# Attention steps in pairs, prompt groups first, and one logarithm and exponential for two groups

## The chip, the cores and the metric

The kernel runs on one Trainium2 chip, on all 8 cores at once. Each core works on its own request group (one sample sequence and two prompts) with the same weights; no core sends anything to another. The time is the device time of the slowest core, in microseconds (us), median of several executions.

Engines in what follows: PE is TensorE, DVE is VectorE, ACT is ScalarE, POOL is GpSimd, SP is SyncE. PSUM has 8 banks of 128 x 512 fp32.

## What is computed

One layer of a diffusion backbone. For each core: 1024 sample tokens and 512 prompt tokens (two prompts of 256), 1024 channels.

```python
shift1, scale1, gate1, shift2, scale2, gate2 = ada_modulation(cond, w_ada, b_ada)
h = rmsnorm(x, n1) * (1 + scale1) + shift1
xf, q, k, v = split(h @ w_in)          # 256 | 768 | 768 | 768
q, k = rmsnorm per 64 channels, rope (sample only)
# 6 heads, two score maps each, sample keys = own 1024 + 512 cached
s = einsum(q, k) * 64 ** -0.5 ; p = softmax(s)
a = p[:, :, 0] - lam * p[:, :, 1]
o = rmsnorm(a @ v, subg) * (1 - lam_init)
mix = concat(fourier_mix(xf), o) @ w_out
x = x + gate1 * mix
h2 = rmsnorm(x, n2) * (1 + scale2) + shift2
x = x + gate2 * conv_glu(h2)           # 2816 hidden channels, 3-tap convolution
```

Outputs are x for both kinds of tokens and the prompts' new keys and values.

## The kernel before, in words

Five programs are written out by hand, one per engine, and joined by semaphores; every engine runs its instructions in the order written. Three stages follow one another: projections, attention, feed-forward. The change is in the attention stage alone.

**Groups and tiles.** Attention is cut into 18 groups (list `groups`): for each of 6 heads a sample group ("s", queries 0 to 511) and behind it a prompt group ("p", both prompts), then for each head a second sample group (queries 512 to 1023). A sample group has 12 tiles of 128 keys, a prompt group 2. Together that is NA = 156 tiles (list `aun`), and one step of the stage handles tile t:

- PE `scores(t)` (L707, L708): two matmuls with 64 rows each, side by side, for the two score maps of a head, into a pair of PSUM banks. There are two such pairs, banks 0-1 and 2-3, used in turn. So scores(t) waits until the exponential of tile t-2 is done (`h.wait_ge(e_ok, t - 1)`).
- ACT L1018: one exponential of the 128 x 1024 scores into one of 8 buffers E.
- PE `weighted_values(u)` (L728): 8 matmuls of 128 x 129 with a tile of values (129th column: the softmax sum), added up in banks 4 to 6 over the tiles of a group.

**End of a group.** DVE `evict` copies banks 4, 5 and 6 out (L1221, L1223, L1225) and takes reciprocals (L1227); the first weighted_values of the next group waits for each copy. DVE `combine` (L1233, L1235, L1238 four times) forms a = p0 - lam p1. POOL squares it (L1475), DVE `sum_of_squares` (L1244, L1247) adds up, ACT `rstd_of_group` takes logarithm and exponential of four numbers per row (L987, L989), DVE `scaled` (L1252, L1254) normalises, PE `transposes` (L685) turns it over in bank 7, and DVE `to_mix` (L1259) reads bank 7.

**Visitors of bank 7.** Bank 7 is shared, one user after another (list `b7_users`): the 17 transposes, 16 `ada_quarter`s (L658: 16 narrow matmuls, read by L1264 on DVE), 8 `out_proj`s of the prompt block (L668: 8 matmuls in three parts of 3, 3 and 2, read by `residual` L1275) and one `sumsq2_all` (L677). A user waits, in `bank7_free`, until DVE has read what the user before it left there.

**Order of the work.** Before the change a small planner decides at which step what is placed: `av_at` gives each step its weighted_values, normally tile t-2 in step t, none in the step after a group's end (DVE is copying) and two in a later step. `ada_step`, `tr_step`, `op_parts` and `ss_parts` give the visitors a step each, so that no two meet. DVE's order comes from `fin_order`, a list of (key, what, number) sorted by key, where the key is meant as a time in steps: "ev" evict, "w" combine, "ss" sum of squares, "on" scaled, "mix" to_mix, "ada" the modulation, "x1" residual, "h2" a chunk of the second norm. POOL's order comes from `pool_order` in the same way. ACT does L987 and L989 for group g behind the exponential of tile `ln_at[g]`.

**Behind the stage** PE does out_proj_unit(1, m) for the first sample block (L775); it starts after the transposes of group 16, and from m = 3 on it waits for `residual` of three units earlier, which stands in DVE's order behind evict, combine and to_mix of the last groups.

Of the kernel before, what the change touches and what calls it, by code (L numbers as in the profile page):

```python
# [24 lines left out]
def build_nc():  # L25
# [31 lines left out]
    with es:  # L57
# [98 lines left out]
        rs = [carve(oS + i * 128 + 96, [128, 4]) for i in range(2)]  # L156
        tsc = [carve(oS + i * 128 + 112, [128, 4]) for i in range(2)]
# [7 lines left out]
        wa1 = [carve(R0 + o_, [128, 8, 256], BF16) for o_ in (113024, 117120, 104736, 108832)]  # L165
# [127 lines left out]
        for hh in range(H):  # L293
            groups.append(("s", hh, 0))
            groups.append(("p", hh, 1024))
# [8 lines left out]
        NA = len(aun)  # L304
        pairs = [(0, 1), (2, 3)]

        av_at = []
        end_step = [0] * NG
        u_next = 0
        while u_next < NA:  # L310
            t = len(av_at)
            here = []
            while u_next < NA and u_next <= t - 2 and len(here) < (2 if t - u_next > 2 else 1):
                gi, ti, first, last = aun[u_next]
                if first and gi > 0 and t < end_step[gi - 1] + 2:
                    break
                if last:
                    end_step[gi] = t
                here.append(u_next)
                u_next += 1  # L320
            assert u_next >= min(t, NA) - NE + 2
            av_at.append(here)
        NSTEP = len(av_at)
        LN_AFTER, TR_AFTER = 8, 11
        ln_at = [min(end_step[g] + LN_AFTER, NA - 1) for g in range(NG)]

        no_av = [t for t in range(3, NSTEP) if len(av_at[t]) == 0]
        two_av = [t for t in range(3, NSTEP) if len(av_at[t]) == 2]
        p_last = [g for g in range(NG) if groups[g][0] == "p"][-1]
        q0_last = [g for g in range(NG) if groups[g][2] == 0][-1]  # L330
        ada_step = sorted(no_av[:9] + ln_at[:2] + ln_at[2:9:2] + [ln_at[7]])[:16]
        assert len(set(ada_step)) == 16
        taken = list(ada_step)
        tr_step = [0] * NG
        for g in range(p_last + 1):
            t = end_step[g] + TR_AFTER
            while t in two_av or any(abs(t - u) < 2 for u in taken):
                t += 1
            tr_step[g] = t
            taken.append(t)  # L340
        op_parts = []
        g, t = p_last + 1, tr_step[p_last] + 2
        while g < NG - 1 or len(op_parts) < 9:
            if t in two_av:
                t += 1
            elif g < NG - 1 and t >= end_step[g] + TR_AFTER:
                tr_step[g] = t
                g, t = g + 1, t + 2
            elif len(op_parts) < 9:
                parts = [u for u in range(t, t + 5) if u not in two_av][:3]  # L350
                op_parts.append(parts)
                t = parts[2] + (4 if len(op_parts) == 8 else 2)
            else:
                t += 1
        op_parts, ss_parts = op_parts[:8], op_parts[8]
        b7_users = [u for t_, u in sorted(
            [(ada_step[n], ("ada", n)) for n in range(16)] + [(tr_step[g], ("tr", g)) for g in range(NG - 1)]
            + [(op_parts[j][0], ("op", j)) for j in range(8)] + [(ss_parts[0], ("ss", 0))])]
        tr_step[NG - 1] = -1
        b7_users.append(("tr", NG - 1))  # L360
        b7_before = {b7_users[i]: b7_users[i - 1] for i in range(1, len(b7_users))}
# [1297 lines left out]
```

## Time and profile before

| what | value |
|---|---|
| device time, median of 3 runs | 768.44 us (765.54 to 782.89) |
| device time of the profiled execution | 766.26 us |
| its span on the slowest core (core 0) | 765.2 us |
| spans of the 8 cores | 760.0 to 765.2 us |
| PE busy | 691.3 us (90%) |
| DVE busy | 382.6 us (50%) |
| ACT busy | 357.0 us (47%) |
| exponentials of the attention stage | 156, from 196.5 to 379.9 us |

Busy time is a share of the whole span. The attention stage is the stretch from 196 to 380 us; in it ACT, not PE, is the engine that is busy nearly throughout. In a timeline a row is the start in us, the duration in us, the engine, the line, the operation with what it writes and reads, and how many instructions are merged; square brackets hold how long the engine sat idle before it and who released it.

### The profile page before, as it was taken

Reading aid. Unit: us, or ns where it says so; the run is one execution under the profiler, and the core shown is the slowest. Engines: PE = TensorE matmul, PEld = TensorE weight load, DVE = VectorE, ACT = ScalarE, POOL = GpSimd, SP = SyncE. Lnnn points to the kernel's source line nnn. Section 1 sums busy time; section 2 is a strip of 40 time slices with the busy share of each in tenths; the row PEclk is TensorE's granted clock in tenths of the full one; section 3 lists DMA queues with packets and bytes.
Section 4 is the critical chain, followed back from the end, with each engine's and each line's share of the span. In section 5 each row is a group of like instructions: output and inputs, shape, how many; then the busy total and the mean of one; then the engine's idle time right before and its main releaser. Section 6 shows DMA issues by size and latency. Waiting matters only on the chain.

```text
span 765.2 us, 13221 instructions; the slowest of 8 cores (760.0 to 765.2 us)
## 1 busy us (share of the span) xinstructions
PE 691.3 (90%) x4522; PEld 343.6 (45%) x4522; DVE 382.6 (50%) x682; ACT 357.0 (47%) x466; POOL 128.5 (17%) x178
## 2 busy tenths in 40 slices
PE   1339799999798998999799999999999999999998
PEld 0124354454465665555444444444444444444443
DVE  0342836566357767444676755555555555211111
ACT  2327546556888899888825533333233333000000
POOL 6001225356222213010013001110011000000000
PEclk9859999999989999999999999999999999999999
DMA  8999813812595619600009903322333122311111
GB/s 236 158 203 211 171 44 60 202 48 92 88 157 93 111 27 177 128 3 1 1 2 159 158 1 55 51 38 52 55 56 56 34 43 39 82 66 55 53 59 55
DMA packets 29600, 64.64 MB, mean 84 GB/s; under 512 B 5344, under 2 KB 12896, under 8 KB 28384
## 3 DMA queue, kind: packets, MB, share of 16 engines
q0 software_dynamic: 20640, 50.34, 37.2%
q1 hardware_dynamic: 8896, 13.46, 5.2%
q8 instruction: 39, 0.64, 0.4%
q14 instruction: 25, 0.20, 0.1%
HBM read 93.15 MB, written 9.44 MB: 134 GB/s over the span
## 4 chain that ended last, share of the span: by engine, by line
PE 75%; DVE 9%; DMA 5%; issue 5%; ACT 4%; POOL 1%; DVEq 0%; another core or an unknown queue 0%; ACTq 0%; POOLq 0%
PE ps_all L864 15%; PE ps_all L815 14%; PE ps_all L826 14%; PE ps_all L510 8%; PE ps_all L728 7%; DMA arena<-w_ada 5%; PE ps_all L707 4%; PE ps_all L612 3%; ACT arena L1018 2%; PE ps_all L775 2%; PE ps_all L668 2%; DVE arena L1290 2%; PE ps_all L610 1%; DVE arena L1238 1%; PE ps_all L519 1%
## 5 line engine op out<-in xcount | busy, mean ns | idle before, releaser
L1018 ACT ACTIVATE arena<-ps_all 128x1024 bf16<-128x1024 f32 x156 | 151.2, 1026 | 20.1 <-PE ps_all L708 19.5
L864 PE MATMUL ps_all<-arena 128*128 128x512 bf16 x528 | 114.1, 379 | 0.0
L826 PE MATMUL ps_all<-arena 128*128 128x512 bf16 x504 | 112.4, 379 | 0.8 <-DVE arena L1361 0.8
L815 PE MATMUL ps_all<-arena 128*128 128x512 bf16 x504 | 112.4, 379 | 0.7 <-DVE arena L1303 0.7
L728 PE MATMUL ps_all<-arena 128*128 128x129 bf16 x1248 | 97.3, 223 | 2.7 <-issue 1.4
L728 PEld LDWEIGHTS ps_all<-arena 128*128 128x128 bf16 x1248 | 72.2, 98 | 35.3 <-issue 34.5
L510 PE MATMUL ps_all<-arena 128*128 128x512 bf16 x336 | 82.6, 391 | 5.1 <-DVE arena L1124 3.8
L864 PEld LDWEIGHTS ps_all<-arena 128*128 128x128 bf16 x528 | 51.6, 98 | 62.4 <-issue 0.3
L826 PEld LDWEIGHTS ps_all<-arena 128*128 128x128 bf16 x504 | 49.3, 98 | 60.5 <-issue 1.2
L815 PEld LDWEIGHTS ps_all<-arena 128*128 128x128 bf16 x504 | 49.3, 98 | 60.4 <-issue 1.2
L1071 ACT ACTIVATE arena<-arena 128x1536 f32<-128x1536 f32 (+1 forms) x22 | 31.3, 1424 | 84.4 <-DVE arena L1364 75.6
L707 PE MATMUL ps_all<-arena 64*128 64x512 bf16 (+1 forms) x168 | 60.9, 374 | 6.8 <-ACT arena L1018 5.6
L1375 DVE SCALAR_TENSOR_TENSOR arena<-ps_all,mods,arena 128x512 f32<-128x512 f32 x24 | 18.0, 751 | 93.6 <-PE ps_all L864 93.6
L708 PE MATMUL ps_all<-arena 64*128 64x512 bf16 (+1 forms) x168 | 61.4, 377 | 0.0
L1368 DVE TENSOR_TENSOR arena<-arena,ps_all 128x512 bf16<-128x512 f32 x63 | 39.6, 683 | 37.2 <-ACT arena L1071 37.2
L1357 DVE SCALAR_TENSOR_TENSOR arena<-ps_all,vec,arena 128x1023 f32<-128x1023 f32 x22 | 28.2, 1282 | 58.6 <-ACT arena L1068 55.9
L510 PEld LDWEIGHTS ps_all<-arena 128*128 128x128 bf16 x336 | 33.2, 100 | 46.1 <-issue 11.8
L1063 ACT ACTIVATE arena<-ps_all,vec 128x1024 f32<-128x1024 f32 x22 | 26.5, 1203 | 48.5 <-PE ps_all L815 48.5
L1160 DVE SCALAR_TENSOR_TENSOR arena<-ps_all,vec,arena 128x512 f32<-128x512 f32 (+1 forms) x36 | 26.9, 748 | 29.0 <-ACT arena L934 27.5
L1481 POOL DMA_DIRECT2D arena<-w_gate x19 | 10.4, 547 | 161.8 <-PE ps_all L826 153.4
L925 ACT ACTIVATE arena<-ps_all 128x512 bf16<-128x512 f32 x36 | 21.5, 597 | 33.6 <-PE ps_all L510 33.1
L1475 POOL TENSOR_TENSOR arena<-arena 128x512 f32<-128x512 f32 x18 | 19.0, 1056 | 106.2 <-DVE arena L1238 106.2
(155 smaller groups left out, 802.0 us busy)
## 6 DMA issues: line engine op xcount, KB each, us to landing
arena<-w_ada POOLq DMA_DIRECT2D x24, 512.0 KB, 8.2
arena<-xT POOLq DMA_DIRECT2D x3, 2048.0 KB, 12.3
yT<-arena SPq DMA_DIRECT2D x24, 256.0 KB, 2.1
arena<-w_gate POOLq DMA_DIRECT2D x22, 256.0 KB, 3.9
arena<-w_up POOLq DMA_DIRECT2D x22, 256.0 KB, 4.6
arena<-w_down POOLq DMA_DIRECT2D x8, 704.0 KB, 7.9
arena<-xT POOLq DMA_DIRECT2D x8, 512.0 KB, 34.6
arena<-w_in POOLq DMA_DIRECT2D x3, 1024.0 KB, 36.9
```

The lines of the kernel that those rows point to most:

```text
L510: ins = h.matmul(bank(pj_banks[u % 4]), win_slots[g][:, k, mc * 128:(mc + 1) * 128], hT[:, k, b * 512:(b + 1) * 512], start=(k == 0), stop ...
L707: h.matmul(bank(pr[0], n, c0), kt[0:64, :], q[0:64, :], start=True, stop=True)
L708: ins = h.matmul(bank(pr[1], n, c0), kt[64:128, :], q[64:128, :], start=True, stop=True)
L728: ins = h.matmul(o_region(r), E[:, r // 4, qb * 128:(qb + 1) * 128], v_tile(g, ti, qb), start=first and r % 3 == 0, stop=last, skip_group_ ...
L815: ins = h.matmul(bank(ffn_bank(f, b)), wg(f)[:, k, :], hT[:, k, b * 512:(b + 1) * 512], start=(k == 0), stop=(k == 7))
L826: ins = h.matmul(bank(ffn_bank(f, 3 + b)), wu(f)[:, k, :], hT[:, k, b * 512:(b + 1) * 512], start=(k == 0), stop=(k == 7))
L864: ins = h.matmul(bank(down_bank(j)), wd[d_][:, f, :], uT[:, f, b * 512:(b + 1) * 512], start=(f == 0), stop=(f == NFC - 1))
L1018: h.activation(out=E.rearrange("p c n -> p (c n)"), in_=ps_all[:, pr[0] * 512: pr[0] * 512 + 1024], func=AF.Exp, scale=0.125).then_inc(e_o ...
L1071: h.activation(out=t1[:, 0:cols], in_=t1[:, 0:cols], func=AF.Silu).then_inc(si_ok, 1)
L1160: h.scalar_tensor_tensor(out=dst, in0=src_, scalar=gcol, in1=ln_r[v % 2], op0=ALU.mult, op1=ALU.mult).then_inc(qn_ok, 1)
L1357: h.scalar_tensor_tensor(out=t1[:, 1:1024], in0=gs[:, 0:1023], scalar=w0, in1=t1[:, 1:1024], op0=ALU.mult, op1=ALU.add).then_inc(cv_ok, 1)
L1368: h.tensor_tensor(out=uT[:, f, b * 512:(b + 1) * 512], in0=t1[:, b * 512:(b + 1) * 512], in1=bank(ffn_bank(f, 3 + b)), op=ALU.mult).then_i ...
```

## The change

- Scores of two steps in a row. The loop of PE goes over 78 pairs p: scores(2p), scores(2p+1), a first slot for visitors (p, 0), weighted_values(2p-2) and (2p-1), a second slot (p, 1). No pair leaves out its weighted_values at a group's end. PSUM banks, and the waits inside `scores` and `weighted_values`, are as before.
- Prompt groups lead: for each head "p" comes before "s". Groups end at pairs `p_end` = 1, 7, 8, 14, 15, 21, 22, 28, 29, 35, 36, 42, 48, 54, 60, 66, 72, 78.
- For the five sample groups 1, 3, 5, 7 and 9 ACT takes one logarithm and one exponential together with the prompt group behind (`rstd_of_two_groups`, on a strided view of both groups' numbers), instead of two and two.
- The visitors have slots written out as tables. The first slot is taken in pairs right behind a group's end (`handover`), else the second. At (7, 1), (13, 1), (14, 1), ... stand transposes, at (8, 0), (9, 0), (10, 1), (15, 0), ... ada_quarters, from (43, 1) on three pairs in a row per out_proj, and at (49, 0), (55, 0), (61, 0), (67, 0), (73, 0) transposes.
- The keys of `fin_order` and `pool_order` are now in pairs. Where a prompt group ends one pair behind a sample group, both evicts come before both combines.
- POOL issues the first two loads of w_ada earlier, into the other two of the four slots.

```diff
-            groups.append(("s", hh, 0))
             groups.append(("p", hh, 1024))
+            groups.append(("s", hh, 0))
...
+        p_end = [max(u for u in range(NA) if aun[u][0] == g) // 2 + 1 for g in range(NG)]
+        handover = set(p + 1 for p in p_end)
+        with_next = [g % 2 == 1 and g < p_last for g in range(NG)]
+        ln_at = [-1 if with_next[g] else min(2 * p_end[g] + 8, NA - 1) for g in range(NG)]
+        def slot(p):
+            return (p, 0 if p in handover else 1)
+        ada_at = [slot(p) for p in (5, 8, 9, 10, 15, 16, 17, 18, 22, 23, 24, 25, 29, 30, 31, 32)]
+        tr_at = [slot(p_end[g] + 6) for g in range(q0_last)] + [(49, 0), (55, 0), (61, 0), (67, 0), (73, 0), (78, 1)]
+        op_at = [[(p, 1 if p == first else slot(p)[1]) for p in (first, first + 1, first + 2)]
+                 for first in (43, 46, 49, 52, 55, 58, 61, 64)]
+        ss_at = [(69, 1), (70, 1), (71, 1)]
+        def done(at):
+            return at[0] + (0.9 if at[1] else 0.4)
+        def combine_key(g):
+            return p_end[g] + (1.57 if p_end[g] + 1 in p_end else 0.6)
+        fin_order = sorted([(p_end[g] + 0.55, "ev", g) for g in range(NG)]
+                           + [(combine_key(g), "w", g) for g in range(NG)]
+                           + [(p_end[g] + 3.3, "ss", g) for g in range(NG - 1)]
+                           + [(p_end[g + with_next[g]] + 4.75, "on", g) for g in range(NG - 1)]
+                           + [(done(tr_at[g]), "mix", g) for g in range(NG - 1)]
+                           + [(done(ada_at[n]), "ada", n) for n in range(16)]
+                           + [(done(ada_at[15]) + 0.05, "g2", 0)]
+                           + [(done(op_at[j][2]), "x1", j) for j in range(8)]
+                           + [(ss_at[2][0] + 1.7 + 0.8 * k, "h2", k) for k in range(8)])
...
+            for p in range(NP + 1):
+                if p < NP:
+                    scores(2 * p)
+                    scores(2 * p + 1)
+                visitors((p, 0))
+                if p > 0:
+                    weighted_values(2 * p - 2)
+                    weighted_values(2 * p - 1)
+                visitors((p, 1))
...
+            def rstd_of_two_groups(g):
+                h.wait_ge(f_vv, g + 1)
+                h.activation(out=rs2, in_=vv2, func=AF.Ln, scale=1.0 / 128, bias=epsc[:]).then_inc(f_ln, 2)
+                h.wait_ge(f_ln, g + 1)
+                h.activation(out=rs2, in_=rs2, func=AF.Exp, scale=-0.5).then_inc(f_rs, 2)
...
-                    if t == op_parts[j][2] + 3:
+                    if t == 2 * op_at[j][2][0] + 4:
                         square_x1(0, j)
```

The order on PE where a group of the second half ends. Before, around steps 108 to 112 (group 13 ends at step 110): 707 and 708 are the scores, 728 weighted_values, 668 a part of out_proj.

```order
L707 MATMUL ps_all<-arena 128x512
L708 MATMUL ps_all<-arena 128x512
L728 MATMUL ps_all<-arena 128x129 x8
L668 MATMUL ps_all<-arena 128x512 x2
L707 MATMUL ps_all<-arena 128x512
L708 MATMUL ps_all<-arena 128x512
L707 MATMUL ps_all<-arena 128x512
L708 MATMUL ps_all<-arena 128x512
L728 MATMUL ps_all<-arena 128x129 x16
```

Now, pairs 48 and 49 (group 12 ends in pair 48): 684 and 685 are the scores, 705 weighted_values, 645 out_proj, 662 the transposes.

```order
L705 MATMUL ps_all<-arena 128x129 x16
L645 MATMUL ps_all<-arena 128x512 x2
L684 MATMUL ps_all<-arena 128x512
L685 MATMUL ps_all<-arena 128x512
L684 MATMUL ps_all<-arena 128x512
L685 MATMUL ps_all<-arena 128x512
L662 MATMUL ps_all<-cbf,arena 128x128 x4
L705 MATMUL ps_all<-arena 128x129 x16
L645 MATMUL ps_all<-arena 128x512 x3
```

Both score steps stand ahead of the weighted values, no step without weighted values is left, and the transposes and the next out_proj now stand one pair behind the out_proj that ended together with the group.

The order on DVE at the same place. Before, group 13: evict (1221 to 1227), residual (1275), combine (1233 to 1238), to_mix (1259).

```order
L1221 COPY arena<-ps_all 128x387
L1223 COPY arena<-ps_all 128x387
L1225 COPY arena<-ps_all 128x258
L1227 RECIPROCAL arena<-arena 128x8
L1275 SCALAR_TENSOR_TENSOR arena<-ps_all,mods,arena 128x512
L1233 SCALAR_TENSOR_TENSOR arena<-arena,lam_t 128x4
L1235 TENSOR_TENSOR arena<-arena 128x4
L1238 SCALAR_TENSOR_TENSOR arena<-arena 128x128 x4
L1259 TENSOR_SCALAR arena<-ps_all,lam_t 128x512
```

Now, group 12: evict (1211 to 1217), combine (1223 to 1228), residual (1265), to_mix (1249).

```order
L1211 COPY arena<-ps_all 128x387
L1213 COPY arena<-ps_all 128x387
L1215 COPY arena<-ps_all 128x258
L1217 RECIPROCAL arena<-arena 128x8
L1223 SCALAR_TENSOR_TENSOR arena<-arena,lam_t 128x4
L1225 TENSOR_TENSOR arena<-arena 128x4
L1228 SCALAR_TENSOR_TENSOR arena<-arena 128x128 x4
L1265 SCALAR_TENSOR_TENSOR arena<-ps_all,mods,arena 128x512
L1249 TENSOR_SCALAR arena<-ps_all,lam_t 128x512
```

The residual, which frees bank 7, has moved behind the combine.

And DVE where a sample group (3) and a prompt group (4) end one pair apart, now: evict of 3, to_mix of 2 (1249), the modulation (1254), evict of 4, then both combines.

```order
L1211 COPY arena<-ps_all 128x387
L1213 COPY arena<-ps_all 128x387
L1215 COPY arena<-ps_all 128x258
L1217 RECIPROCAL arena<-arena 128x8
L1249 TENSOR_SCALAR arena<-ps_all,lam_t 128x512
L1254 TENSOR_TENSOR mods<-ps_all,vec 128x4
L1211 COPY arena<-ps_all 128x387
L1213 COPY arena<-ps_all 128x387
L1215 COPY arena<-ps_all 128x258
L1217 RECIPROCAL arena<-arena 128x8
L1223 SCALAR_TENSOR_TENSOR arena<-arena,lam_t 128x4
```

The combines have moved behind the second evict, and to_mix and the modulation stand between the two.

## Rows read from the trace of the kernel before

**Rows 1.** One line's instructions: the exponential of the scores, L1018.

```profile
L1018 ACT ACTIVATE arena<-ps_all x156: 1005/1023/1085, 196.5 to 378.9; 128x1024 bf16<-128x1024 f32 x156
```

**Rows 2.** Waits of ACT, 190 to 395 us: total us, times, longest.

```profile
ACT arena L1018 <- PE ps_all L708: 19.5, 39, 1.8
```

**Rows 3.** Timeline of ACT: 14 exponentials apart, and a logarithm.

```profile
286.77 1.94 ACT L1018 ACTIVATE arena<-ps_all 128x1024 bf16<-128x1024 f32 x2
...
302.30 1.94 ACT L1018 ACTIVATE arena<-ps_all 128x1024 bf16<-128x1024 f32 x2
304.13 0.30 ACT L987 ACTIVATE arena<-arena,epsc 128x4 f32<-128x4 f32 x1
```

**Rows 4.** Timeline of all engines, 304.6 to 312.6 us: one group's end.

```profile
304.66 4.77 ACT L1018 ACTIVATE arena<-ps_all 128x1024 bf16<-128x1024 f32 x5
...
305.83 0.37 PE L707 MATMUL ps_all<-arena 64*128 64x512 bf16 x1 [0.30 <-ACT arena L1018]
...
306.15 0.63 PE L728 MATMUL ps_all<-arena 128*128 128x129 bf16 x8
...
306.94 0.39 PE L707 MATMUL ps_all<-arena 64*128 64x512 bf16 x1
...
307.26 0.63 PE L728 MATMUL ps_all<-arena 128*128 128x129 bf16 x8
307.79 0.55 DVE L1221 COPY arena<-ps_all 128x387 f32<-128x387 f32 x1
307.82 0.39 PE L707 MATMUL ps_all<-arena 64*128 64x512 bf16 x1
...
309.13 0.39 PE L707 MATMUL ps_all<-arena 64*128 64x512 bf16 x1
...
309.24 0.20 DVE L1227 RECIPROCAL arena<-arena 128x8 f32<-128x8 f32 x1
309.45 1.08 PE L728 MATMUL ps_all<-arena 128*128 128x129 bf16 x16
...
309.87 1.14 DVE L1238 SCALAR_TENSOR_TENSOR arena<-arena 128x128 f32<-128x128 f32 x4
310.46 0.39 PE L707 MATMUL ps_all<-arena 64*128 64x512 bf16 x1
...
310.79 0.63 PE L728 MATMUL ps_all<-arena 128*128 128x129 bf16 x8
...
312.00 0.39 PE L707 MATMUL ps_all<-arena 64*128 64x512 bf16 x1
...
312.54 1.02 ACT L1018 ACTIVATE arena<-ps_all 128x1024 bf16<-128x1024 f32 x1 [0.51 <-PE ps_all L708]
```

**Rows 5.** Timeline of PE around an ada_quarter, 220 us.

```profile
219.96 0.63 PE L728 MATMUL ps_all<-arena 128*128 128x129 bf16 x8
...
220.90 0.39 PE L707 MATMUL ps_all<-arena 64*128 64x512 bf16 x1
```

**Rows 6.** Timeline, 341 to 344 us: a wait for bank 7.

```profile
341.45 0.75 DVE L1259 TENSOR_SCALAR arena<-ps_all,lam_t 128x512 bf16<-128x512 f32 x1
...
342.56 0.81 PE L668 MATMUL ps_all<-arena 128*128 128x512 bf16 x3 [1.09 <-DVE arena L1259]
...
343.84 1.02 ACT L1018 ACTIVATE arena<-ps_all 128x1024 bf16<-128x1024 f32 x1 [1.76 <-PE ps_all L708]
```

**Rows 7.** Timeline behind the last exponential, 379 to 392 us.

```profile
379.66 0.69 DVE L1290 TENSOR_TENSOR arena<-arena 128x512 f32<-128x512 f32 x1
...
381.11 0.69 DVE L1290 TENSOR_TENSOR arena<-arena 128x512 f32<-128x512 f32 x1
...
383.58 0.38 PE L685 MATMUL ps_all<-cbf,arena 128*128 128x128 bf16 x4 [3.98 <-DVE arena L1254]
...
391.39 0.81 PE L775 MATMUL ps_all<-arena 128*128 128x512 bf16 x3
```

**Rows 8.** Windows of one core: length; busy us of PE, PEld, DVE, ACT, POOL; PEclk; DMA share, GB/s.

```profile
385.50:386.50 1.00, 1.00 (x4) 0.34 (x3) 0.89 (x3) 0.00 (x0) 0.00 (x0) 0.50 0.00 0
```

More of the change, by code:

```diff
@@ L293, in build_nc @@
         for hh in range(H):
+            groups.append(("p", hh, 1024))
             groups.append(("s", hh, 0))
-            groups.append(("p", hh, 1024))
         for hh in range(H):
@@ L304, in build_nc @@
         NA = len(aun)
+        NP = NA // 2
         pairs = [(0, 1), (2, 3)]
[L307 to L354, printed above, removed]
@@ L355, in build_nc @@
-        op_parts, ss_parts = op_parts[:8], op_parts[8]
+        p_end = [max(u for u in range(NA) if aun[u][0] == g) // 2 + 1 for g in range(NG)]
+        p_last = max(g for g in range(NG) if groups[g][0] == "p")
+        q0_last = max(g for g in range(NG) if groups[g][2] == 0)
+        handover = set(p + 1 for p in p_end)
[3 more added lines that the diff above has]
+            return (p, 0 if p in handover else 1)
@@ L358, in build_nc @@
-            + [(op_parts[j][0], ("op", j)) for j in range(8)] + [(ss_parts[0], ("ss", 0))])]
-        tr_step[NG - 1] = -1
+            [(ada_at[n], ("ada", n)) for n in range(16)] + [(tr_at[g], ("tr", g)) for g in range(NG - 1)]
+            + [(op_at[j][0], ("op", j)) for j in range(8)] + [(ss_at[0], ("ss", 0))])]
         b7_users.append(("tr", NG - 1))
         b7_before = {b7_users[i]: b7_users[i - 1] for i in range(1, len(b7_users))}
-        ATT_STEPS = max(NSTEP, t + 1)
+        def done(at):
+            return at[0] + (0.9 if at[1] else 0.4)
@@ L381, in k_tile @@
+        pool_order = sorted([(combine_key(g) + 0.9, "sq", g) for g in range(NG)]
+                            + [(done(ada_at[n - 4]) + 0.02, "wa", n) for n in range(4, 16)]
+                            + [(done(ada_at[15]) + 0.02, "wout", 0)]
+                            + [(p_end[p_last] + 1 + f, "gux", f) for f in range(NX)])
         def k_tile(g, ti, p_):
@@ L747, in early_up, with visitors @@
                 ins.then_inc(ux_mm, 1)
-            for t in range(ATT_STEPS):
-                if t < NA:
-                    scores(t)
-                if t < NSTEP:
-                    for u in av_at[t]:
-                        weighted_values(u)
-                if t in tr_step:
-                    transposes(tr_step.index(t))
-                if t in ada_step:
-                    ada_quarter(ada_step.index(t))
-                for j in range(8):
-                    if t in op_parts[j]:
-                        out_proj(j, op_parts[j].index(t))
-                if t in ss_parts:
-                    sumsq2_all(ss_parts.index(t))
+            def visitors(at):
+                if at in tr_at:
+                    transposes(tr_at.index(at))
+                if at in ada_at:
+                    ada_quarter(ada_at.index(at))
+                for j in range(8):
+                    if at in op_at[j]:
+                        out_proj(j, op_at[j].index(at))
+                if at in ss_at:
+                    sumsq2_all(ss_at.index(at))
+            for p in range(NP + 1):
[7 more added lines that the diff above has]
+                visitors((p, 1))
             def sumsq2(i, m):
@@ L1453, in pool_program @@
             h.wait_ge(qk_ok, 24)
+            load_wa1(0)
+            load_wa1(1)
+            h.wait_ge(v_mm, 12)
+            h.wait_ge(pj_mm, NU)
             h.wait_ge(d_nv[0], 32)
@@ L1459, in pool_program @@
             h.wait_ge(kc_ok, 6)
-            for n in range(4):
-                load_wa1(n)
+            load_wa1(2)
+            load_wa1(3)
             for key, what, n in pool_order:
```

26 lines of the change are left out of this document (7 added, 19 removed).

## The prediction

> **What bounds the kernel now.** I read the source view of L1018 first: 156 exponentials, the first starting at 196.5 us and the last at 378.9 [rows 1], so 182.4 us from start to start. Then the waits of ACT: 19.5 us over 39 waits, for PE's scores [rows 2]. Two exponentials merged take 1.94 us and one alone takes 1.02, so where ACT is the bound they start 0.92 us apart [rows 3, 4]. 156 x 0.92 is 143.5. A logarithm and exponential between two of them costs 0.52: from 302.30 to 304.66 is two starts and one such pair, 2.36 - 1.84 [rows 3, 4]. So ACT bounds the attention stage, and PE's lateness is what could be won. From 286.77 to 302.30 lie 14 exponentials and two pairs of L987 and L989: 15.53 us, of which 12.9 + 1.04 is ACT's own work and 1.6 is lost [rows 3].
>
> Then the timeline of all engines, for the small delays [rows 4]:
> - exponential's start to the start of the scores that wait for its bank: 304.66 to 305.83, 1.17.
> - scores to weighted values: 305.83 to 306.15, 0.32. Weighted values to the next scores: 307.26 to 307.82, 0.56. Two tiles of values in a row: 309.45 to 310.46, 1.01, so the second adds 0.45.
> - scores to their exponential: 312.00 to 312.54, 0.54.
> - visitors: transposes 0.23 (306.15 to 306.94, less 0.56), a part of three out_proj matmuls 0.65 (310.79 to 312.00, less 0.56), a part of two by that 0.43; an ada_quarter 0.38 (219.96 to 220.90, less 0.56) [rows 5].
> - group end on DVE: weighted values start 307.26, first copy 307.79 (+0.53), reciprocals done 309.44 (+2.18), combine done 311.01 (+3.75).
>
> **The change, part by part.**
>
> *The pair itself.* Before, scores(t) wait for the exponential of t-2, and only one tile of values lies between two scores, so PE works one exponential ahead. Now two tiles of values, and every visitor, stand between scores(2p+1) and scores(2p+2), while scores(2p+1) still can't start until exponential 2p-1 has freed its bank. That closes a loop: start of exponential 2p-1, 1.17 to scores(2p+1), 0.32 and 0.45 and 0.56 to scores(2p+2), 0.54 to exponential 2p+2, 0.92 to exponential 2p+3: 3.96 us for 4 exponentials, 0.99 each against 0.92. A visitor V in the pair lengthens it by all of V, and so does what ACT does between exponentials 2p+2 and 2p+3. Two such loops interleave, one through even and one through odd pairs, so without other waits the stage takes about 39 x 3.96 = 154.4 plus half of all visitors (16 x 0.38 + 17 x 0.23 + 8 x 1.73 + 1.73 = 25.6) plus half of ACT's extras (12 pairs of L987 and L989, 6.2, and 8 squares and the block's pair, about 5.5): 154.4 + 18.7 = 173. That is 9 below 182.4, as visitors cost only half.
>
> *One logarithm for two groups.* 17 pairs in the stage become 12: 5 x 0.52 = 2.6 us of ACT less. It is in the sum above.
>
> *Bank 7.* This decides. Each visitor waits until DVE has read the one before, and DVE takes its list in order. I walked one group end of each kind; A is the start of the last weighted values of the ending group, at 0.
>
> Second half, four times (pairs 49, 55, 61, 67): out_proj ends in (48, 1), and DVE has evict (to 2.18), combine (to 3.75) and only then the residual of it (0.75, to 4.5). The transposes in (49, 0) could start at 1.8, but wait for that. The one such wait in the trace has 0.36 between the end of DVE's read (342.20) and PE's start (342.56), and 1.09 us of PE idle became 1.76 on ACT [rows 6]. So the transposes start at 4.86, and the values behind them at 5.2 and 5.6; out_proj in (49, 1) waits for to_mix until 6.5, takes 0.65, and scores(100) start at 7.2, its exponential at 7.8. ACT had exponentials 98 and 99 to do, until 3.4: it idles 4.4 us. After that the loop runs: the group needs 17.8 us from last values to last values. Of pair 67 only the first wait holds, since no out_proj follows: 16.1. Pair 43 has no transposes in the first slot; its out_proj waits for to_mix behind evict and combine until 4.86: 16.4.
>
> Sample and prompt group end one pair apart, four times with ada_quarters: the transposes stand in (14, 1), their to_mix behind evict (2.18 to 2.95), and ada_quarter in (15, 0) starts at 3.2 instead of 1.6: ACT idles 2.0. Then come the second evict and both combines (to 9.2), and ada_quarter in (17, 1) waits for the one read behind them: PE at 9.6 instead of 8.5, ACT idles 1.4 more. The cycle of 14 exponentials comes to 17.8 (17.4 the first time, 16.7 the one without ada_quarters) against 15.53 measured.
>
> Sum of the walk, from exponential 0: 15.3 to the end of group 1, 17.4 + 3 x 17.8 + 16.7 for the five cycles, 16.4 + 3 x 17.8 + 16.1 for the groups to pair 72, together 188.7.
>
> *The end.* Before, the first thing of the projection that waits for DVE's backlog is its fourth unit, at 391.39, 194.9 after exponential 0 [rows 1, 7]. Now DVE has, from the last values of pair 72: evict and combine 3.75, eight h2 chunks of 1.45 (379.66 to 381.11 [rows 7]) 11.6, to_mix twice 1.5, sum and scaling 1.9, evict and combine of group 17 again 3.4, residual 0.75: 22.9, and PE at 23.3. So 188.7 + 23.3 = 212.0 against 194.9: +17.1. PE's 3.98 us wait for the transposes [rows 7] mostly goes, as DVE starts its h2 chunks earlier against the last exponential; that is in the 23.3.
>
> *Clock.* 3.98 us of idle PE were followed by the lower clock of 1.2 GHz, granted 0.50 [rows 7, 8]; 1.09 us were not followed by it: the three matmuls behind take 0.81 as they do at 391.39 [rows 6, 7]. Bounds for the new idle stretches of 1.5 to 3 us: nothing, or some 1.7 us at each of ten ends (half of a stretch about as long as the 3.98 us that came before it). Nearest to the row is a third of them: 3 x 1, so +3 us.
>
> *Loads.* The two earlier loads of w_ada are first used at pair 5, some 11 us on; the earlier use is covered by them. Nothing either way; if the load is late, 2 us once.
>
> *After the stage* nothing changes.
>
> Own time of the profiled execution 766.3 + 17.1 + 3 = 786.4; it lies 2.2 below the median, so 788 for the median, 2.6% slower.
>
> **What speaks against.** From 307.26 to 307.82 the change from values to scores costs 0.56 where a further tile of values costs 0.45, and scores to values cost 0.32 for about 0.21 of streaming [rows 4]: some 0.2 us per pair is spent in going to and fro, which the change halves. The Trainium skill states it too: changing the tiling mode drains TensorE (TensorEngine Tiling (Array Packing), Key Properties). By that alone 78 x 0.2 = 16 us of PE time would go. But in the loop PE waits for a bank between the two scores, so that time is not on it; it counts only where PE never waits.
>
> **Rivals.**
> 1. *PE's saving decides* (faster). If the waits for bank 7 stay short and PE is the bound, ACT's 19.5 us of waits [rows 2] go for the most part, and 2.6 of logarithms, and 3 at the end: 768.4 - 25 = 743; with half of it 756. For it: the 19.5 us are real, and visitors stand in slots behind waits that are there anyway. Against: the loop of 3.96, which no visitor's place changes. It decides if PE idles less than 1 us at the group ends.
> 2. *The loop alone* (about the same). The waits for bank 7 cost PE but half of the walk, because DVE is ready earlier than it says: the walk has some 26 us of them over the 173 us, so 768.4 + 17 - 13 = 772.
> 3. *The clock falls at every group end* (slower still): 17.1 + 17 on 768.4: 803. For it: 3.98 us of idle sufficed once [rows 8]. Against: 1.09 did not.
> 4. *The change doesn't do what it says*: the scores can't run two in a row, since the second waits for its bank. It is true in my forecast as well, and has no price of its own; if exponentials of a quiet pair come 0.92 apart all the same, 11 us fall away and the time is 777.
>
> **How the numbers follow.** The slow cases (forecast 788, rival 3 at 803) have 0.43 and 0.17; rival 4's 777 and rival 2's 772 have 0.12 and 0.13, and rival 1 0.15 (of which 0.13 below 753). A measurement of this kernel tells a change of about 2%, 15 us, from none: below 753 faster, above 784 slower. That gives 0.13 faster, 0.27 same, 0.60 slower. The likeliest case's own range is 779 to 797. The range for 8 in 10 reaches down past rivals 4 and 2 to 758 and up to rival 3 with a margin, 806.
>
> **What would show each step.** Right: ACT's waits for L708 grow from 19.5 to some 40 us or more; in quiet pairs the exponentials come in twos, 0.92 and then about 1.06 apart; in pairs 49, 55 and 61 the transposes wait some 3 us for the residual and ACT idles over 4 us; from last values to last values there are about 17.8 us. The last exponential starts some 200 us after the first. Wrong: if the first slot's visitors wait under 1 us, or the whole stage stays below 180 us, bank 7 was not the point and rival 1 or 2 holds. If the clock row shows 0.50 behind most group ends, rival 3.

## The result, and the profile after

The changed kernel takes 791.37 us (median of 4 runs, 789.43 at the lowest) against 766.99 for the kernel before on the same chip: a ratio of 1.0335, 95% interval [1.0309, 1.036]. In some executions the cores of a die show a lower clock and take longer: medians are of all executions, ratios compare the undisturbed ones alone, and of e4, where half were disturbed, only the ratio is given. The profiled execution took 792.03 us, its span is 791.0.

The source view of the exponential's line in the kernel after, which answers to [rows 1]:

```profile
L1006 ACT ACTIVATE arena<-ps_all x156: 1006/1024/1042, 197.0 to 407.7; 128x1024 bf16<-128x1024 f32 x156
```

The waits of ACT and of PE in the kernel after, between 190 and 415 us (total us, times, longest), ACT's being what [rows 2] were before:

```profile
ACT arena L1006 <- PE ps_all L685: 48.9, 40, 5.7
...
PE ps_all L684 <- ACT arena L1006: 19.2, 38, 1.8
PE ps_all L662 <- DVE arena L1265: 11.4, 4, 3.0
PE ps_all L635 <- DVE mods L1254: 4.5, 4, 1.3
PE ps_all L635 <- DVE arena L1249: 4.4, 4, 1.3
PE ps_all L645 <- DVE arena L1249: 2.1, 1, 2.1
```

An exponential lasts what it lasted. From the first to the last start there are now 210.7 us instead of 182.4, and ACT's waits for scores rose from 19.5 to 48.9. The lines below the first of PE are the users of bank 7 (662 transposes, 635 ada_quarter, 645 out_proj), waiting for DVE: 22.4 us in 13 waits.

The timeline at the end of group 12, in the kernel after, where [rows 4] show one of before (1211 evict, 1228 combine, 1265 residual):

```profile
318.39 0.56 DVE L1211 COPY arena<-ps_all 128x387 f32<-128x387 f32 x1 [3.89 <-PE ps_all L705]
...
318.93 0.39 PE L684 MATMUL ps_all<-arena 64*128 64x512 bf16 x1
...
319.16 0.38 PE L684 MATMUL ps_all<-arena 64*128 64x512 bf16 x1
...
319.48 1.94 ACT L1006 ACTIVATE arena<-ps_all 128x1024 bf16<-128x1024 f32 x2 [0.47 <-PE ps_all L685]
...
320.49 1.14 DVE L1228 SCALAR_TENSOR_TENSOR arena<-arena 128x128 f32<-128x128 f32 x4
321.54 0.74 DVE L1265 SCALAR_TENSOR_TENSOR arena<-ps_all,mods,arena 128x512 f32<-128x512 f32 x1
...
322.43 0.58 PE L662 MATMUL ps_all<-cbf,arena 128*128 128x128 bf16 x4 [2.89 <-DVE arena L1265]
...
322.81 1.94 PE L705 MATMUL ps_all<-arena 128*128 128x129 bf16 x16
324.97 0.74 PE L645 MATMUL ps_all<-arena 128*128 128x512 bf16 x2 [0.22 <-issue]
...
325.64 0.39 PE L684 MATMUL ps_all<-arena 64*128 64x512 bf16 x1
...
326.19 1.02 ACT L1006 ACTIVATE arena<-ps_all 128x1024 bf16<-128x1024 f32 x1 [4.77 <-PE ps_all L685]
```

Read it from the bottom: ACT idled 4.77 us for scores(100). These stood behind out_proj, the values and the transposes, and the transposes waited 2.89 us for the residual, which DVE did last of evict, combine and residual. Windows over the same place (columns as in [rows 8]) show that the matmuls behind the wait ran at a granted clock of 0.50, 1.2 GHz; for that reason 16 matmuls of values take 1.94 us instead of 1.08:

```profile
322.00:323.00 1.00, 0.57 (x6) 0.60 (x7) 0.28 (x1) 0.00 (x0) 0.81 (x1) 0.50 0.00 0
323.00:324.00 1.00, 1.00 (x12) 1.00 (x10) 0.87 (x2) 0.00 (x0) 0.00 (x0) 0.50 0.00 0
```

A window over the whole stage, after:

```profile
197.00:408.00 211.00, 166.88 (x1942) 107.99 (x1952) 109.87 (x293) 159.49 (x191) 31.67 (x42) 0.93 0.41 70
```

And the same of the kernel before:

```profile
196.50:380.00 183.50, 168.04 (x1964) 103.95 (x1964) 105.28 (x289) 161.67 (x201) 31.83 (x42) 0.98 0.45 81
```

The mean clock is 0.93 against 0.98, and PE's busy time is nearly the same: the 27 us more are idle time of PE. That doesn't make the lower clock free. Windows of 1 us add up to some 31 us at 0.50 in this stage (eight stretches) against some 7 before (one, at 210 to 217 us), and the slower matmuls are part of the busy time. What keeps it level, in part at least, is that the instructions of a pair now overlap more: two scores in a row start 0.23 apart, and each lasts 0.39.

Where the time came in, by the first copy of each evict. The rows are DVE's timeline after, for the groups that end in pairs 7, 14, 35, 42, 48, 54, 60, 66 and 72:

```profile
214.14 0.56 DVE L1211 COPY arena<-ps_all 128x387 f32<-128x387 f32 x1 [3.03 <-PE ps_all L705]
...
232.01 0.56 DVE L1211 COPY arena<-ps_all 128x387 f32<-128x387 f32 x1 [0.57 <-PE ps_all L705]
...
285.91 0.56 DVE L1211 COPY arena<-ps_all 128x387 f32<-128x387 f32 x1 [0.57 <-PE ps_all L705]
...
300.77 0.56 DVE L1211 COPY arena<-ps_all 128x387 f32<-128x387 f32 x1 [0.57 <-PE ps_all L705]
...
337.29 0.56 DVE L1211 COPY arena<-ps_all 128x387 f32<-128x387 f32 x1 [3.62 <-PE ps_all L705]
...
356.55 0.56 DVE L1211 COPY arena<-ps_all 128x387 f32<-128x387 f32 x1 [3.99 <-PE ps_all L705]
...
376.26 0.56 DVE L1211 COPY arena<-ps_all 128x387 f32<-128x387 f32 x1 [3.89 <-PE ps_all L705]
...
394.27 0.56 DVE L1211 COPY arena<-ps_all 128x387 f32<-128x387 f32 x1 [3.25 <-PE ps_all L705]
```

The last values of a group start 0.53 ahead of its first copy ([rows 4], 307.26 and 307.79). So the prediction's walk can be laid beside the trace:

| from last values to last values | predicted | measured | difference |
|---|---|---|---|
| exponential 0 to pair 7 | 15.3 | 16.6 | +1.3 |
| pair 7 to 35, four cycles with ada_quarters | 17.4 + 3 x 17.8 = 70.8 | 71.8 | +1.0 |
| pair 35 to 42, without | 16.7 | 14.9 | -1.8 |
| pair 42 to 48 | 16.4 | 17.6 | +1.2 |
| pair 48 to 66, three groups | 53.4 | 57.9 (18.9, 19.3, 19.7) | +4.5 |
| pair 66 to 72 | 16.1 | 18.0 | +1.9 |
| pair 72 to the fourth unit's start | 23.3 | 23.2 | -0.1 |
| sum | 212.0 | 219.9 | +7.9 |

The fourth unit of the projection starts at 416.97 in the kernel after:

```profile
416.97 1.24 PE L757 MATMUL ps_all<-arena 128*128 128x512 bf16 x5
```

That is 219.9 after exponential 0, where before it was 194.9: 25.0 of the 25.8 us by which the span grew. Exponential 0 itself is 0.5 later, and what stands behind that unit takes 374.0 us (791.0 less 416.97) against 373.8 (765.2 less 391.39).

### The profile page after: what moved, and what is told of

It reads as the page before. It is cut to its first block, busy times and chain, and to the rows that moved or that the text cites. A ratio compares the mean times of both kernels' runs of the same rounds, so it can differ in the third digit from the quotient of the medians.

```text
span 791.0 us, 13143 instructions; the slowest of 8 cores (787.4 to 791.0 us)
## 1 busy us (share of the span) xinstructions
PE 686.6 (87%) x4464; PEld 348.0 (44%) x4522; DVE 385.1 (49%) x682; ACT 355.6 (45%) x456; POOL 128.6 (16%) x178
## 4 chain that ended last, share of the span: by engine, by line
PE 66%; DVE 11%; issue 8%; ACT 7%; DMA 5%; POOL 1%; DVEq 0%; ACTq 0%; another core or an unknown queue 0%; POOLq 0%
PE ps_all L846 14%; PE ps_all L797 13%; PE ps_all L808 13%; PE ps_all L487 8%; DMA arena<-w_ada 5%; PE ps_all L705 5%; ACT arena L1006 5%; PE ps_all L684 3%; PE ps_all L589 3%; DVE arena L1228 2%; DVE arena L1280 2%; PE ps_all L757 2%; PE ps_all L587 1%; DVE arena L1213 1%; PE ps_all L645 1%
## 5 line engine op out<-in xcount | busy, mean ns | idle before, releaser
L1006 ACT ACTIVATE arena<-ps_all 128x1024 bf16<-128x1024 f32 x156 | 151.6, 1022 | 50.3 <-PE ps_all L685 48.9
L705 PE MATMUL ps_all<-arena 128*128 128x129 bf16 x1248 | 91.1, 229 | 0.3 <-issue 0.2
L705 PEld LDWEIGHTS ps_all<-arena 128*128 128x128 bf16 x1248 | 77.2, 102 | 20.7 <-issue 20.3
L846 PEld LDWEIGHTS ps_all<-arena 128*128 128x128 bf16 x528 | 51.6, 98 | 62.4 <-issue 0.3
L684 PE MATMUL ps_all<-arena 64*128 64x512 bf16 (+1 forms) x168 | 57.9, 384 | 21.2 <-ACT arena L1006 19.2
L808 PEld LDWEIGHTS ps_all<-arena 128*128 128x128 bf16 x504 | 49.2, 98 | 60.5 <-issue 1.2
L797 PEld LDWEIGHTS ps_all<-arena 128*128 128x128 bf16 x504 | 49.2, 98 | 60.4 <-issue 1.2
L685 PE MATMUL ps_all<-arena 64*128 64x512 bf16 (+1 forms) x168 | 58.8, 389 | 0.0
L487 PEld LDWEIGHTS ps_all<-arena 128*128 128x128 bf16 x336 | 33.3, 101 | 45.0 <-issue 10.7
L684 PEld LDWEIGHTS ps_all<-arena 64*128 64x128 bf16 x168 | 13.4, 94 | 53.9 <-issue 49.5
## 6 DMA issues: line engine op xcount, KB each, us to landing
arena<-xT POOLq DMA_DIRECT2D x3, 2048.0 KB, 12.5
```

The source lines that it names most:

```text
L487: ins = h.matmul(bank(pj_banks[u % 4]), win_slots[g][:, k, mc * 128:(mc + 1) * 128], hT[:, k, b * 512:(b + 1) * 512], start=(k == 0), stop ...
L684: h.matmul(bank(pr[0], n, c0), kt[0:64, :], q[0:64, :], start=True, stop=True)
L685: ins = h.matmul(bank(pr[1], n, c0), kt[64:128, :], q[64:128, :], start=True, stop=True)
L705: ins = h.matmul(o_region(r), E[:, r // 4, qb * 128:(qb + 1) * 128], v_tile(g, ti, qb), start=first and r % 3 == 0, stop=last, skip_group_ ...
L797: ins = h.matmul(bank(ffn_bank(f, b)), wg(f)[:, k, :], hT[:, k, b * 512:(b + 1) * 512], start=(k == 0), stop=(k == 7))
L808: ins = h.matmul(bank(ffn_bank(f, 3 + b)), wu(f)[:, k, :], hT[:, k, b * 512:(b + 1) * 512], start=(k == 0), stop=(k == 7))
```

## The experiments

Experiments e1 to e7, e9 and e11 are edits of the changed kernel, e8 and e10 of the kernel before. "Stage" is the time from the first exponential's start to the last one's, in the profiled execution: 210.7 after, 182.4 before.

### e1: combines behind the next reads of bank 7

```diff
         def combine_key(g):
-            return p_end[g] + (1.57 if p_end[g] + 1 in p_end else 0.6)
+            return p_end[g] + (1.57 if p_end[g] + 1 in p_end else 1.45)
```

The number moves the combines of the second half, and those of the prompt groups in the first half too.

> The changed kernel with the combines of all groups but a sample group before a prompt group moved behind the next reads of bank 7 in DVE's order (key p_end + 1.45 instead of 0.6); nothing else. Theory (the waits for bank 7 behind evict and combine make the loss): the residual is read at 2.95 instead of 4.5 after the last weighted values, so the four waits of the transposes fall from some 2.9 us to 1.3, and the third ada_quarter of a cycle no longer waits; 1.6 x 4 + 1.5 + 4 x 1.3 = 13 us, up to 20 with lower-clock stretches that fall away: 771 to 779 against 791. Rival (two scores in a row are themselves the loss): at most 3 us less, 788 to 792.

Measured: 776.7 us, ratio 1.0132 [1.0108, 1.0157], stage 195.4, ACT's waits 33.5 us. The same place as above, now:

```profile
315.71 0.39 PE L662 MATMUL ps_all<-cbf,arena 128*128 128x128 bf16 x4 [1.08 <-DVE arena L1265]
...
317.53 0.59 PE L645 MATMUL ps_all<-arena 128*128 128x512 bf16 x2 [0.52 <-DVE arena L1249]
...
318.60 1.08 PE L705 MATMUL ps_all<-arena 128*128 128x129 bf16 x16
318.61 1.02 ACT L1006 ACTIVATE arena<-ps_all 128x1024 bf16<-128x1024 f32 x1 [2.33 <-PE ps_all L685]
```

A window of e1 over that place:

```profile
315.50:319.50 4.00, 3.27 (x42) 2.40 (x44) 2.16 (x8) 1.68 (x2) 1.02 (x1) 1.00 0.00 0
```

One number in DVE's table takes 14.7 us off. The transposes wait 1.08 instead of 2.89, ACT 2.33 instead of 4.77, and the clock stays at 1.00 in this place. From the copy of pair 42 to that of pair 72 the stage takes 79.5 us instead of 93.5, so 14.0 of the 15.3 us that it loses lie in the second half. The reads of bank 7 that stood behind the combine, the residual above all, were the largest cost of the change, together with the lower clock that followed the waits for them.

### e2: slots moved as well, and both combines later everywhere

```diff
-        tr_at = [slot(p_end[g] + 6) for g in range(q0_last)] + [(49, 0), ...
-        op_at = [[(p, 1 if p == first else slot(p)[1]) for p in (first, first + 1, first + 2)]
+        tr_at = [(p_end[g] + 6, 0 if p_end[g] + 6 in p_end else 1) for g in range(q0_last)] + [(49, 0), ...
+        op_at = [[(p, 0 if p in p_end else 1) for p in (first, first + 1, first + 2)]
...
-            return p_end[g] + (1.57 if p_end[g] + 1 in p_end else 0.6)
+            return p_end[g] + (2.42 if p_end[g] + 1 in p_end else 1.45)
```

With this the visitor of the pair in which a group ends stands ahead of the weighted values, so DVE can read bank 7 before the evict is due.

> As e1, and the visitors that end together with a group sit in the first slot of that pair (transposes at (7,0), (14,0) ..., the last part of out_proj at (48,0), (54,0), (60,0), (66,0)), so that DVE reads them before the evict; both combines behind the second ada_quarter's read. Theory: hardly a wait for bank 7 over 0.5 us is left, no lower clock in the stage, and what stays is the loop of 3.96 us per 4 exponentials: first to last exponential 176 to 184 us (changed kernel 210, before 182), time 752 to 768. Rival (pairs are the loss): over 780.

Measured: 768.56 us, ratio 1.0032 [1.0019, 1.0045], stage 186.5: just above what was expected of the theory, 2.5 us in the stage. ACT's and PE's waits, in e2:

```profile
ACT arena L1006 <- PE ps_all L685: 24.6, 47, 1.8
...
PE ps_all L684 <- ACT arena L1006: 19.1, 31, 1.8
...
PE ps_all L662 <- DVE arena L1249: 2.3, 5, 0.6
PE ps_all L635 <- DVE mods L1254: 1.3, 3, 0.4
```

The waits for bank 7 fell from 22.4 us to 4.9 (with out_proj's 1.3), and with them went nine tenths of the loss: 0.32% is left of 3.35%. The low clock went as well (some 7 us of it in the stage instead of 31), so e2 doesn't tell the waits from the clock that follows them. What is left of PE's waits is the loop between the two scores: 19.1 us, as in the kernel after (19.2). It didn't turn into a gain.

### e9: the slots alone

The first two lines of e2's diff, with the combines where the change put them.

> Only the slots of the transposes and out_proj move (as in e2_slots), the combines stay where the change put them. Bank 7 as a chain of readers: the transposes in pairs 49, 55 and 61 no longer wait for the residual, since it is read before the evict, but mix stands behind the combine, so the out_proj in the second slot waits some 1.5 to 2 us for it; the prompt group's combines still stand ahead of the modulation: 775 to 783, between e1 (776.7) and the change (791.4). If the combine keys alone did it and the slots nothing: 788 to 792. If the slots alone did it: 767 to 771, as e2.

Measured: 777.67 us, ratio 1.0157 [1.0135, 1.018], stage 197.0. As expected, the wait moved from the transposes to the out_proj behind them, which needs to_mix, and to_mix now stands behind the combine. PE's waits in e9:

```profile
PE ps_all L645 <- DVE arena L1249: 6.0, 3, 2.0
```

The three waits of that line, in PE's timeline of e9:

```profile
317.36 0.81 PE L645 MATMUL ps_all<-arena 128*128 128x512 bf16 x3 [2.02 <-DVE arena L1249]
...
335.58 1.44 PE L645 MATMUL ps_all<-arena 128*128 128x512 bf16 x3 [2.01 <-DVE arena L1249]
...
354.12 0.81 PE L645 MATMUL ps_all<-arena 128*128 128x512 bf16 x3 [2.01 <-DVE arena L1249]
```

e9 also shows what a fall of the clock costs. Its cores run the same program, and each has the second of these waits, 2.0 to 2.2 us long. On cores 2 and 7 a granted clock of 0.50 followed it, on the six others 1.00. First copies of the evicts of pairs 54 and 60, on core 7 and on core 0:

```profile
331.33 0.55 DVE L1211 COPY arena<-ps_all 128x387 f32<-128x387 f32 x1
...
349.88 0.55 DVE L1211 COPY arena<-ps_all 128x387 f32<-128x387 f32 x1
```

```profile
328.65 0.55 DVE L1211 COPY arena<-ps_all 128x387 f32<-128x387 f32 x1
...
346.10 0.55 DVE L1211 COPY arena<-ps_all 128x387 f32<-128x387 f32 x1
```

That is 18.55 us with the fall and 17.45 without; the other cores have 18.56 (core 2) and 17.45 to 17.47. So the fall cost 1.1 us.

In the stage, e1 is worth 15.3 us, e9 13.7, both (e2, which also moves the sample and prompt groups' combines) 24.2.

### e3: the two scores of a pair apart again

All slots, tables and merged logarithms as in the change; only the order inside a pair goes back to one tile of values between two scores.

```diff
                     scores(2 * p)
-                    scores(2 * p + 1)
                 visitors((p, 0))
                 if p > 0:
                     weighted_values(2 * p - 2)
+                if p < NP:
+                    scores(2 * p + 1)
+                if p > 0:
                     weighted_values(2 * p - 1)
```

> The changed kernel with PE's order inside a pair undone: scores(2p), first slot, weighted_values(2p-2), scores(2p+1), weighted_values(2p-1), second slot; tables and DVE's order as changed. Theory (bank 7 decides, the pair adds 0.07 us per exponential): quiet stretches at 0.92 to 0.94 us per exponential instead of 0.99, some 10 us less, but at a group's end only one exponential is in hand when PE stops, some 0.9 us more idle of ACT at each of 11 ends: 783 to 796. Rival (the pair is the loss): 775 or less.

Measured: 794.67 us, ratio 1.037 [1.0351, 1.0389], at the upper end of the expectation. Between visitors ACT now runs without gaps. Timeline of ACT, after:

```profile
285.88 10.11 ACT L1006 ACTIVATE arena<-ps_all 128x1024 bf16<-128x1024 f32 x10
```

And in e3:

```profile
293.68 5.60 ACT L1008 ACTIVATE arena<-ps_all 128x1024 bf16<-128x1024 f32 x6 [0.55 <-PE ps_all L685]
```

Start to start that is (10.11 - 1.02) / 9 = 1.01 after, and (5.60 - 1.02) / 5 = 0.92 in e3. So the loop is real. But e3 as a whole isn't faster: with the scores apart, PE has the second scores still ahead of it when a visitor waits, and ACT's waits are 49.6 us against 48.9. Two scores in a row cost a little in quiet stretches and give it back at the waits. That reading isn't shown by itself: e3 also has more of the low clock, some 41 us in the stage against 31.

### e6: e2 with the scores apart

> The kernel of e2 with PE's order inside a pair undone (scores, values, scores, values). With the waits for bank 7 gone, this shows what two scores in a row cost or bring by themselves. Theory of the loop: quiet exponentials come every 0.92 instead of 0.99 us, but each visitor costs more, and the first values of a group come 1.1 us earlier and wait for the evict: between 3 us less and 5 us more than e2, 765 to 774. Rival (two scores in a row bring PE 0.2 us per pair, which the order undone loses): 10 us or more above e2, 778 up.

Measured: 767.09 us, ratio 1.0021 [1.001, 1.0033]; ACT's waits are 23.6 us, and PE's for exponentials 8.1 instead of 19.1. It lies 0.1% from e2: with the waits for bank 7 gone too, two scores in a row neither win nor lose anything to speak of.

### e4: no merged logarithms

```diff
-        with_next = [g % 2 == 1 and g < p_last for g in range(NG)]
+        with_next = [False for g in range(NG)]
```

> The changed kernel with a logarithm and an exponential for every group alone (17 pairs of small ACT instructions in the stage instead of 12). Theory: 5 x 0.52 = 2.6 us more where ACT or the loop through it is the bound, so 791 to 795. Rival (the sample group's results come late because they wait for the prompt group's): less than 790.

Measured: ratio 1.0406 [1.0353, 1.0459], that is 0.7% or 5.4 us more than the change's own ratio, with intervals that overlap. It is above the 791 to 795 that were expected (1.0406 times 767 is 798). The stage is 216.5 us against 210.7, and ACT's waits for scores are 51.1 instead of 48.9. The stage of e4 also holds some 37 us of the low clock against 31. The merged logarithm is worth something between 1 and 10 us; the 2.6 predicted lie within, and are not shown closer than that.

### e5 and e7: ACT's small work behind an odd exponential

In e5 (e2 with this) the logarithm, the squares and the sumsq block's pair stand one exponential later, outside the loop between even and odd.

```diff
-        ln_at = [-1 if with_next[g] else min(2 * p_end[g] + 8, NA - 1) for g in range(NG)]
+        ln_at = [-1 if with_next[g] else min(2 * p_end[g] + 9, NA - 1) for g in range(NG)]
...
-                    if t == 2 * op_at[j][2][0] + 4:
+                    if t == 2 * op_at[j][2][0] + 3:
...
-                if t == 2 * ss_at[2][0] + 2:
+                if t == 2 * ss_at[2][0] + 3:
```

> The kernel of e2 with ACT's small work (logarithm and exponential of groups and of the block, squares) behind odd exponentials instead of even ones. Theory of the loop: between exponentials 2p and 2p+1 such work lengthens the loop by all of itself, between 2p+1 and 2p+2 it fills time in which ACT waits for scores anyway; some 11 us of such work, of which half was on the loop: 3 to 6 us less than e2, 762 to 766 against 768.6. Rival (ACT's sum is what counts, wherever its work stands): the same as e2 within 1 us.

Measured: 765.74 us, ratio 1.001 [0.9999, 1.0021], stage 182.8. That is 2 to 3 us less than e2, somewhat short of the expectation; PE's waits for exponentials fall from 19.1 to 11.2. About 1 us of it may be the clock: e2 has one more fall in the stage (372 to 375 us), which e5 hasn't. In e7 the scores stand apart as in e6:

> e5 and e6 together: order inside a pair undone, small work of ACT behind odd exponentials. Theory: without the loop it makes no difference behind which exponential the small work stands, so the same as e6 within 1.5 us. Rival: it gains here as much as in e5.

Measured: 769.48 us, ratio 1.0056 [1.0038, 1.0073]: 2.4 us slower than e6 where no difference was expected. Its transposes wait 4.1 us for `scaled` (e5 1.9), as that gets its numbers one exponential later. Whether that is the whole of the 2.4 us was not tried.

### e8 and e10: the same lesson in the kernel before

e8 moves every combine of the kernel before one step later:

```diff
-                           + [(end_step[g] + 0.6, "w", g) for g in range(NG)]
+                           + [(end_step[g] + 1.6, "w", g) for g in range(NG)]
```

> The kernel before with one number changed: the combine's key in DVE's order is a group's end plus 1.6 steps instead of 0.6, so that reads of bank 7 in the step behind a group's end come first. Theory: the 1.76 us wait of ACT near 343 us and the waits of ada_quarters for DVE's reads (2.3 us) shrink: 2 to 5 us less than before, 761 to 764 against 765.3. Rival (those waits are covered elsewhere): within 1 us of before.

Measured: 763.75 us, ratio 0.9975 [0.9961, 0.9988], stage 178.6, ACT's waits 16.2 us against 19.5: within the 761 to 764 expected. What is left at the end of the stage is the wait of the transposes of [rows 7], 3.8 us in e8. e10 is e8 with four of the eight h2 chunks taken out of DVE's list and put behind the residuals of the projection:

```diff
-                           + [(ss_parts[2] + 3.5 + 1.5 * k, "h2", k) for k in range(8)])
+                           + [(ss_parts[2] + 3.5 + 1.5 * k, "h2", k) for k in range(4)])
...
+                if m % 2 == 0:
+                    norm2_chunk(0, 4 + m // 2)
```

> The kernel before with the combines one step later (e8, 763.7) and four of the eight chunks of the second norm moved behind the residuals of the projection that follows the stage. If DVE's list of chunks is what PE waits for behind the last exponential: PE's 3.98 us wait for the transposes shrinks to under 1 us and no low clock follows it, 757 to 761. If the chunks only move the wait to the units behind (POOL or DVE late there): 762 to 765.

Measured: 758.77 us, ratio 0.9907 [0.9885, 0.9929], within the 757 to 761 expected. Timeline of e10, where [rows 7] are of before:

```profile
376.99 1.02 ACT L1018 ACTIVATE arena<-ps_all 128x1024 bf16<-128x1024 f32 x1
...
378.51 0.38 PE L685 MATMUL ps_all<-cbf,arena 128*128 128x128 bf16 x4 [0.84 <-DVE arena L1254]
...
384.64 1.89 PE L775 MATMUL ps_all<-arena 128*128 128x512 bf16 x8
```

A window of e10 over it, where [rows 8] are of before:

```profile
378.50:389.00 10.50, 10.16 (x55) 4.92 (x57) 9.37 (x21) 2.28 (x5) 1.04 (x1) 1.00 0.01 2
```

The wait is 0.84 us instead of 3.98, the matmuls behind it run at full clock, and the fourth unit starts 7.7 us behind the last exponential's start (384.64 less 376.99) instead of the 12.5 of before (391.39 less 378.9 [rows 1, 7]). That is the fastest kernel of this study, faster than both the one before and the changed one.

### e11: the same move in e5

> The same move of four chunks in the changed kernel with all mended orders (e5, 765.7). If the tail's DVE backlog still sets when the fourth unit starts: 761 to 764, 2 to 5 below e5. If it is already covered: 765 to 766.

Measured: 763.22 us, ratio 0.9968 [0.9953, 0.9984]: 2.5 us off e5, at the near end of what was expected. With every order mended, the paired form beats the kernel before by 0.3% and stays 4.5 us behind e10.

## Why the prediction was right, and where it was off

- **Direction and time.** 788 was predicted with 758 to 806 as the range, 791.4 measured; 2.6% slower was predicted, 3.4% measured. The own time of the profiled execution was put at 786.4 and was 792.0.
- **The loop of the pair**, 0.99 per exponential: 1.01 measured over ten quiet ones. e3 confirms it, with 0.92 as soon as the scores stand apart. PE's wait between the two scores (19.2 us in 38 waits) is that loop. Rival 4 (777) is out.
- **The switch between scores and values.** The Trainium skill's drain at a change of tiling mode (TensorEngine Tiling (Array Packing), Key Properties) agrees with the rows: two scores in a row start 0.23 apart (318.93, 319.16), and values start 0.32 behind scores [rows 4]. But what that spares PE is not on the path. e6 goes to and fro twice as often as e2 and takes no longer (767.09 and 768.56 us).
- **Bank 7 decides.** In pair 49 the transposes were to wait until 4.86 from the start of the last values; they start at 322.43, and 317.86 + 4.86 is 322.72. ACT was to idle 4.4 and did 4.77. The out_proj of that pair was to wait for to_mix; in the trace the slower values last longer than that wait would have. e1 and e9 take the waits for bank 7 away in part, e2 all but 4.9 of 22.4 us, and nine tenths of the loss go. Rivals 1 and 2 rested on short waits, and are out. Rival 1 would also need a gain once the waits are gone; e2 shows none.
- **The sample and prompt groups' cycles**: 17.8 predicted (17.4 for the first), 17.9 to 18.0 measured. The cycle without ada_quarters was put at 16.7 and took 14.9: PE's timeline from 286 to 297 us has no wait for DVE, and the walk had charged one. The first stretch took 1.3 more than the walk; one of the falls of the clock (199 to 202 us) is in it. These two nearly cancel, which is luck.
- **The clock** is the term that was mis-sized: 3 us were taken, within bounds of 0 to 17. The prediction let a third of ten group ends pay 1 us each. On core 0, the slowest, all five ends of the second half (pairs 43, 49, 55, 61, 67) are followed by a granted clock of 0.50, and so are three further places. What a fall costs is seen between cores. From the copy of pair 42 to that of pair 48 core 0, with a fall, takes 17.62 us (the rows above), and core 1, without one, 16.18:

```profile
300.14 0.56 DVE L1211 COPY arena<-ps_all 128x387 f32<-128x387 f32 x1 [0.57 <-PE ps_all L705]
...
316.32 0.56 DVE L1211 COPY arena<-ps_all 128x387 f32<-128x387 f32 x1 [3.68 <-PE ps_all L705]
```

The six others, without a fall, take 16.2 as well. From pair 48 to 54 core 0 takes 18.9, and cores 2 and 4, which have no fall there, 18.0. With e9's 1.1 that is 0.9 to 1.4 us a fall, so an estimate of some 5 to 6 us for the five, against the 3 taken; the five groups together overran the walk by 7.6. Without a fall the walk is near: 16.2 for 16.4, 18.0 for 17.8. From pair 60 to 66 (19.7) the low clock lasts from 359 to 366 us, twice as long as elsewhere. The remaining 2 us or so aren't assigned. The row that the prediction leaned on (1.09 us idle, no fall) wasn't near the new waits of 2.1 to 3.0 us. Rival 3 named the right mechanism, but with ten ends at 1.7 us: in the second half its sign, 0.50 behind most group ends, came true at about two thirds of that price, in the first half it hardly did. 25.0 us at the fourth unit lie between 17.1 + 3 and 17.1 + 17.
- **One logarithm for two groups**: 2.6 us expected, e4 gives 5.4 with an interval too wide to tell it from 2.6.
- **The end**: 23.3 from the last values of pair 72 to the fourth unit, 23.2 measured.
- **What no run undid**: the prompt groups' lead, and the two earlier loads. e2 keeps both and is 0.3% from the kernel before, so they don't carry the 3.4%; what they are worth by themselves is open.

## What to carry to other kernels

When a change reorders the engine in the middle, the order of its partners is part of the change: here the position of the combines in DVE's list cost 15 us, and with every order mended the paired form (e5) only came level with the kernel before. Look for resources shared one user after another, and let the reader that frees them stand ahead of work whose result isn't needed yet. And count a wait on PE twice: for its length, and for what the matmuls behind it take if the clock has fallen.

## What the runs showed of the hardware

One and the same wait of PE was followed by the lower clock in one place and not in another. In the kernel after, waits of 1.05 to 1.34 us for bank 7 were mostly followed by a full clock, but the one that ended at 252.54 (1.05 us) by 0.50 from 254 on. In e1 the four waits of the transposes (1.03 to 1.38 us) all kept it, but two of its ada_quarters' waits (1.27 and 1.04 us, ended at 216.53 and 234.01) were followed by 0.50. e9 has the same wait three times on core 7 (its rows above: 2.02, 2.01, 2.01 us): behind the first and the second, windows read 0.50, behind the third 1.00 throughout. Windows of core 7, columns as before:

```profile
319.00:320.00 1.00, 1.00 (x12) 1.00 (x10) 0.00 (x0) 1.00 (x2) 0.00 (x0) 0.50 0.00 0
...
336.00:337.00 1.00, 1.00 (x5) 0.16 (x5) 0.69 (x2) 0.00 (x0) 0.00 (x0) 0.50 0.00 0
...
355.00:356.00 1.00, 1.00 (x15) 0.60 (x12) 0.24 (x2) 0.59 (x1) 0.00 (x0) 1.00 0.06 16
```

And core 0 behind its second wait, where core 7 has 0.50:

```profile
334.00:335.00 1.00, 1.00 (x19) 0.84 (x16) 0.16 (x1) 0.82 (x1) 0.00 (x0) 1.00 0.00 0
```

So the same program can lose about a microsecond at a wait or not, from core to core of one execution. No run here shows what decides.

A fall need not cost anything. The one at 254 us in the kernel after lies in a cycle of 17.98 us (249.97 to 267.95, by the copies of evict), where the cycles on either side, without a fall, take 17.96. The next ada_quarter but one waited 0.45 us there instead of 1.33, which fits slower matmuls using up time that PE would have spent waiting.
